# Attention's group weights spread by one fp32r matmul over high and low parts, in place of plain fp32

## The chip, the cores and the metric

The kernel runs on one core of a Trainium2 chip. The metric is the device time of one execution in microseconds, given as the median of several runs. A core has five engines that work beside each other: TensorE (PE in the profile; PEld is its weight load), VectorE (DVE), ScalarE (ACT), GpSimd (POOL) and SyncE (SP, which issues transfers). They wait for each other by semaphores.

## What is computed

One layer of an encoder runs on two request groups with shared weights, a prompt of 1024 tokens and a sample of 512. Three groups of attention heads with different dilations give three outputs and three softmax denominators per head; the outputs are merged by weights that are a softmax over the groups. Beside it stands a Fourier mixing, then gates, an output projection and an expert layer.

```python
wts = jax.nn.softmax(jnp.stack(lses, axis=0), axis=0)
att = jnp.sum(wts[..., None] * jnp.stack(outs, axis=0), axis=0)
four = fourier_mix(u)
mix = gates[:, :, 0] * (att @ w_attn_br[l]) + gates[:, :, 1] * (four @ w_four_br[l])
x = x + mix @ w_out[l]
x = x + expert_choice(rmsnorm(x, norm2_g[l]), ...)
```

Everything is float32. The large matmuls before and after this place are already done in fp32r with operands that are cut into a high and a low part, in three matmuls each.

## The kernel before

For each of the two request groups `s` the function `mixer(s)` runs as one block of the program, with one stream of instructions per engine in the order in which the code is written, then `gating(s)` as the next block; after both comes the loop over 16 experts. Engines meet at the end of each block.

In `mixer(s)` TensorE first projects and does the attention of the three head groups, unit by unit. The outputs stay transposed in `OT` (features on partitions, tokens along the row), scaled by each group's own denominator. Meanwhile the row maxima and denominators of every group go through DRAM (`store_stats`, `load_stats`) into `comb`, tokens on partitions. Near the end VectorE (`weights_before`, `weights_after`) makes the 3 x 4 weights per token, `wtmp`.

Then comes the Fourier stage, a loop over six channel groups `c` of 128. TensorE's order in one turn is `positions(c, 0)`, `over_channels(c - 1)`, `positions(c, 1)` and, for as many turns as there are items, `spread(c - 1)`. In the first turn `turn_weights` stands in the spread's place: it transposes `wtmp` so that the 12 weights of a token lie on 12 partitions. ScalarE copies that from PSUM to `WT` (L867), 512 tokens at a time, and also evicts the position sums (`sums`) and half of the channel results (`even_part`). VectorE's order in one turn is `fourier(c - 1)`, ten additions and subtractions on the channel results, and `merge(c - 1)`.

An item is a pair of heads and 512 tokens: four for the prompt, two for the sample. `spread(i)` (L712 to L721) is three matmuls, one per head group. Each multiplies a table of zeros and ones `sel` (12 rows by 128) with 512 columns of `WT` (12 rows), and so puts the weight of a token and head on the 64 partitions on which that head's features lie; the three results go to PSUM banks 5 to 7. `merge(i)` multiplies them with the three attention outputs and adds the products. `spread(0)` waits for ScalarE's copies (`a_ev`), each later one for the multiplications of the merge before it (`a_m`), since they read the same banks. `over_channels(c)` waits for the first six operations of `fourier(c - 1)` (`f_ab`). `positions` and `over_channels` use banks 0 to 3.

SP loads `sel` from the table `chan` (L566) between the load of the position table and that of the channel table (L569); all three count on `f_tab`, for which TensorE waits ahead of the Fourier stage. GpSimd has next to nothing in `mixer`: two memsets in the prompt's block. In `gating(s)` it loads the residual and scales it.

Of the kernel before, what the change touches and what calls it, by code (L numbers as in the profile page):

```python
# [27 lines left out]
F32 = mybir.dt.float32  # L28
F32R = mybir.dt.float32r
U32 = mybir.dt.uint32  # L30
ALU = mybir.AluOpType
ACT = mybir.ActivationFunctionType
AX = mybir.AxisListType

P = 128
# [5 lines left out]
CH = 512  # L41
NCH = TOKENS // CH
HD = 64
HEADS = 4
GROUPS = ((128, 1), (512, 4), (2048, 16))
NG = len(GROUPS)
# [15 lines left out]
AROW = GW + 2 * HEADS  # L62
TOEP = 384
KB = 1024

# [37 lines left out]
def channel_table():  # L105

    c = np.arange(P)
    angle = 2 * np.pi * ((c[:, None] * c[None, :]) % P) / P
    pick = np.zeros((P, NG, HEADS // 2, 2, HD))  # L110
    for g in range(NG):
        for h in range(HEADS):
            pick[g * HEADS + h, g, h // 2, h % 2] = 1.0
    return np.concatenate([np.cos(angle), np.sin(angle), pick.reshape(P, -1)], 1).astype(np.float32)

# [63 lines left out]
def encoder(nc, x, rel_bias, norm1_g, w_in, w_attn_br, w_four_br, w_gate, b_gate, w_out, norm2_g,  # L180
            w_router, w_eg, w_eu, w_ed, final_g, identity, one_hot, pos_prompt, pos_sample, chan, y):
    ctx = ExitStack()
    with ctx:
        ARENA = 16.125 * KB

        def at(name, kb, shape, dt=F32):

            return nc.alloc_sbuf_tensor_at(name, list(shape), dt, offset=int(ARENA + kb * KB))

        def sem(name):  # L190
            return ctx.enter_context(nc.semaphore(name))

        def sems(name, n):
# [67 lines left out]
        abcd = at("abcd", 154, [P, 4, CH // 2])  # L261
        chan_sb = at("chan_sb", 158, [P, 2, P])
        wtmp = at("wtmp", 159, [P, 480])
        WT = at("WT", 186, [NG * HEADS, 1024])
        sel = at("sel", 190, [NG * HEADS, 2 * NG, P])
        comb = at("comb", 193, [P, NG, 8, 2 * HEADS])

# [30 lines left out]
        h = at("h", 173, [P, 4, CAP])  # L299
# [9 lines left out]
        ps = ctx.enter_context(nc.psum_tensor("ps", [P, 8, 512], F32))  # L309
# [11 lines left out]
        n_T, n_high, n_cut = sem("n_T"), sem("n_high"), sem("n_cut")  # L321
# [7 lines left out]
        f_tab, f_e, f_eev, f_f, f_x, f_ab, f_out, f_zero = (sem(n) for n in (  # L329
            "f_tab", "f_e", "f_eev", "f_f", "f_x", "f_ab", "f_out", "f_zero"))  # L330
        a_w, a_exp, a_T, a_ev, a_b, a_m, a_f = (sem(n) for n in ("a_w", "a_exp", "a_T", "a_ev", "a_b", "a_m", "a_f"))
        r_top, r_idf, r_iT, r_fin = (sem(n) for n in ("r_top", "r_idf", "r_iT", "r_fin"))
        r_clear, r_pick, g2_ld, g2_T, r_wrz, r_wr = (sem(n) for n in ("r_clear", "r_pick", "g2_ld", "g2_T", "r_wrz", "r_wr"))

# [40 lines left out]
        def mixer(s):  # L375
            base, n = SEQS[s]
            nt, nch = n // P, n // CH
# [7 lines left out]
            x0 = sum(SEQS[r][1] // P for r in range(s))  # L385
# [3 lines left out]
            batch0 = sum(SEQS[r][1] // CH for r in range(s))  # L389
# [9 lines left out]
            def slot(p):  # L399

                for g in range(NG):
                    if 0 <= p - phase0[g] < U + 3:
                        return g, p - phase0[g]
                return None, None
# [4 lines left out]
            def evicted(p):  # L409

                done = sum(1 for q in range(p + 1) if by_dve(q) == by_dve(p))
                before = sum(1 for r in range(s) for t in TILES[r] if (t.kind in "VK") == by_dve(p))
                return (ev_d if by_dve(p) else ev_a), before + done
# [38 lines left out]
            def bias_of(g, t, h):  # L452
                if t.classes > 1:
                    return same[:, h, :]
                return band[:, g * HEADS + h, t.bias:t.bias + sum(w for _, w, _ in t.keys)]
# [24 lines left out]
            with nc.Block() as block:  # L480
                @block.sync
                def _(sp):
# [31 lines left out]
                    def store_stats(g):  # L514
                        sp.wait_ge(s_exp, 4 * (unit0 + U * (g + 1)))
                        r = classes_apart(s, g)
                        rows = statrows[g, base:base + n, :].rearrange("(i r) f -> r i f", r=r)
                        for i, t in enumerate(UNITS[s][g]):
                            sp.dma_start(rows[t.r, t.q0:t.q0 + P, :], rowstat[:, g, i, :]).then_inc(rs_st, 16)
# [43 lines left out]
                    block_done(9)  # L563
                    sp.wait_ge(s_max, 4 * (unit0 + len(units)))
                    sp.dma_start(tab[s][:, :, :], (pos_prompt, pos_sample)[s].rearrange("(t p) k -> p t k", p=P)).then_inc(f_tab, 16)
                    sp.dma_start(sel[:, :, :], chan[0:NG * HEADS, 2 * P:].rearrange("g (m c) -> g m c", c=P)).then_inc(f_tab, 16)  # L566
                    store_stats(NG - 1)
                    sp.wait_ge(o_mm, unit0 + len(units))
                    sp.dma_start(chan_sb[:, :, :], chan[:, 0:2 * P].rearrange("p (m c) -> p m c", c=P)).then_inc(f_tab, 16)  # L569
# [2 lines left out]
                @block.gpsimd  # L572
                def _(pool):
                    if s == 0:
                        pool.memset(relb[BUCKETS:BUCKETS + 1, :], NEG).then_inc(t_masked, 1)
                        pool.wait_ge(n_cut, nt)
                        pool.memset(wrg[:, :, E:2 * E], 0.0).then_inc(r_wrz, 1)

                @block.tensor
                def _(pe):  # L580
# [131 lines left out]
                    def spread(i):  # L712
                        hp, c = items[i]
                        if i == 0:
                            pe.wait_ge(a_ev, batch0 + nch)
                            pe.wait_ge(*evicted(len(tiles) - 1))
                        else:
                            pe.wait_ge(a_m, 3 * (it0 + i))
                        for g in range(NG):
                            mm = pe.matmul(ps[:, 5 + g, :], sel[:, 2 * g + hp, :], WT[:, c * CH:(c + 1) * CH], start=True, stop=True)  # L720
                        mm.then_inc(a_b, 1)  # L721

                    def turn_g2():
# [6 lines left out]
                    for p in range(len(tiles)):  # L730
# [8 lines left out]
                        g, j = slot(p)  # L739
# [21 lines left out]
                def _(act):  # L761
# [46 lines left out]
                    def sums(c, par):  # L808
                        act.wait_ge(f_e, da0 + 2 * c + par + 1)
                        if c >= 2:  # L810
                            act.wait_ge(f_f, 2 * (db0 + c - 1))
                        act.activation(eo[:, c % 2, par, 0:half], ps[:, par, 0:half], ACT.Copy).then_inc(f_eev, 1)

                    def even_part(c):
                        act.wait_ge(f_f, 2 * (db0 + c) + 1)
                        if c >= 2:
                            act.wait_ge(f_ab, 6 * (db0 + c - 1))
                        act.activation(xsb[:, c % 2, 0:half], ps[:, 2, 0:half], ACT.Copy).then_inc(f_x, 1)
# [12 lines left out]
                    for p in range(len(tiles)):  # L831
# [16 lines left out]
                        g, j = slot(p)  # L848
# [10 lines left out]
                    for c in range(F_GROUPS):  # L859
                        sums(c, 0)  # L860
                        if c:
                            even_part(c - 1)
                        sums(c, 1)
                        if c == 0:
                            for b in range(nch):
                                act.wait_ge(a_T, batch0 + b + 1)
                                act.activation(WT[:, b * CH:(b + 1) * CH], ps[0:NG * HEADS, 4 + b, :], ACT.Copy).then_inc(a_ev, 1)  # L867
                    even_part(F_GROUPS - 1)

                @block.vector  # L870
                def _(dve):
# [102 lines left out]
                    def merge(i):  # L974
                        hp, c = items[i]
                        cols = slice(c * CH, (c + 1) * CH)
                        to = FL[:, c, hp, :]
                        o = [OT[s][:, g, hp, cols] for g in range(NG)]
                        dve.wait_ge(a_b, it0 + i + 1)
                        dve.tensor_tensor(to, ps[:, 5, :], o[0], ALU.mult).then_inc(a_m, 1)  # L980
                        dve.tensor_tensor(o[1], ps[:, 6, :], o[1], ALU.mult).then_inc(a_m, 1)
                        dve.tensor_tensor(o[2], ps[:, 7, :], o[2], ALU.mult).then_inc(a_m, 1)
                        dve.wait_ge(a_m, 3 * (it0 + i + 1))
                        dve.tensor_tensor(to, to, o[1], ALU.add).then_inc(a_f, 1)
                        dve.wait_ge(a_f, 2 * (it0 + i) + 1)
                        dve.tensor_tensor(to, to, o[2], ALU.add).then_inc(a_f, 1)
# [39 lines left out]
                    for p in range(len(tiles)):  # L1026
# [15 lines left out]
                        g, j = slot(p)  # L1042
# [21 lines left out]
                        if p == len(tiles) - 2:  # L1064
                            weights_before()
                            weights_after()
                            for i in (2, 3):
                                dve.memset(abcd[:, i, 0:1], 0.0).then_inc(f_zero, 1)
                    dve.wait_ge(f_zero, 2 * (s + 1))
                    for c in range(F_GROUPS):  # L1070
                        if c:
                            fourier(c - 1)
                        if 0 <= c - 1 < len(items):
                            merge(c - 1)
# [35 lines left out]
        def gating(s):  # L1110
# [49 lines left out]
            with nc.Block() as block:  # L1160
# [260 lines left out]
                def _(dve):  # L1421
# [103 lines left out]
                    if s:  # L1525
# [8 lines left out]
                        dve.wait_ge(r_fin, 2)  # L1534

        mixer(0)
        gating(0)
        mixer(1)
        gating(1)

# [378 lines left out]
```

## Time and profile before

| | |
|---|---|
| time, median of three runs | 3124.96 us (3124.76 to 3126.41) |
| profiled execution | 3122.43 us |
| its span, first to last instruction | 3120.6 us |
| TensorE busy | 2973.2 us, 95% |
| VectorE busy | 1887.8 us, 60% |
| ScalarE busy | 1458.2 us, 47% |
| GpSimd busy | 167.5 us, 5% |
| mean granted clock of TensorE | 0.978 |

Busy times are shares of the span. A matmul's record runs until its modelled end, and the next starts before it, so the distance of two starts tells what a matmul costs in a row. A plain fp32 matmul stands in the trace as two records, an fp32r matmul as one.
### The profile page before, as it was taken

To read this page: it belongs to the slowest core of one execution; us is meant where nothing else is said; L and a number is where in the kernel's file an instruction comes from. 1 tells how busy PE (TensorE), PEld (TensorE's weight loads), DVE (VectorE), ACT (ScalarE), POOL (GpSimd) and SP (SyncE) were. 2 spreads that over 40 slices of the span, in tenths; PEclk is the share of its full clock that TensorE was granted. 3 is DMA by queue.
4 is the path that set the end of the run, shared out by engine and by line. 5 is a ranking of instruction groups with operands and counts; after the bars stand their busy time and mean duration, and the time that the engine had idled before them with its cause. 6 is when DMAs were issued, how large, how long until landed. Compare 5 with 4: busy or idle time off the path is not lost.

```text
span 3120.6 us, 44917 instructions
## 1 busy us (share of the span) xinstructions
PE 2973.2 (95%) x17588; PEld 2648.5 (85%) x17588; DVE 1887.8 (60%) x2703; ACT 1458.2 (47%) x1928; POOL 167.5 (5%) x177
## 2 busy tenths in 40 slices
PE   6999998999869999599999999999999999999997
PEld 6887957888658778499999999999999999999996
DVE  4322234444257643477777777778777777777776
ACT  3322313233323232355555556556555555655655
POOL 0000000001100000200000001100000000100000
PEclk9999999999989999799999999999999999999998
DMA  4221104335252033577777777777777777786876
GB/s 143 85 67 55 58 1 128 104 92 175 79 170 94 25 108 128 202 233 239 228 250 248 240 232 253 237 241 243 246 225 253 243 240 237 239 254 222 259 238 232
DMA packets 487556, 565.35 MB, mean 181 GB/s; under 512 B 23851, under 2 KB 398259, under 8 KB 487340
## 3 DMA queue, kind: packets, MB, share of 16 engines
q1 hardware_dynamic: 474748, 518.24, 50.9%
q0 software_dynamic: 12720, 45.88, 5.4%
q8 instruction: 63, 1.03, 0.1%
q14 instruction: 25, 0.20, 0.0%
HBM read 524.59 MB, written 39.47 MB: 181 GB/s over the span
## 4 chain that ended last, share of the span: by engine, by line
PE 57%; DVE 0%; DMA 0%; ACT 0%; issue 0%; POOL 0%; POOLq 0%; ACTq 0%; DVEq 0%
PE ps L1677 26%; PE ps L1679 12%; PE ps L1696 4%; PE ps L1700 4%; PE ps L1697 4%; PE ps L1698 4%; PE ps L1701 4%; PE ps L1660 0%; PE ps L1662 0%; DMA xgS<-normed,idx_inS 0%; DVE raw L1850 0%; ACT fsquare L1773 0%; POOL out_y_dram L1647 0%; DVE xsplit L1796 0%; DVE xgP L1874 0%
## 5 line engine op out<-in xcount | busy, mean ns | idle before, releaser
L1677 PE MATMUL ps<-xsplit,wh 128*128 128x384 f32 x4096 | 1168.3, 359 | 2.7 <-DVE xsplit L1796 2.7
L1679 PE MATMUL ps<-xsplit,wl 128*128 128x192 f32 x4096 | 1026.4, 251 | 0.0
L1789 DVE TENSOR_TENSOR wl<-raw,wh 128x2048 fp32r<-128x2048 f32 x384 | 876.5, 2283 | 92.0 <-ACT wh L1722 90.8
L1722 ACT ACTIVATE wh<-raw 128x2048 fp32r<-128x2048 f32 x384 | 733.9, 1912 | 312.3 <-PE ps L1701 297.9
L1679 PEld LDWEIGHTS ps<-xsplit,wl 128*128 128x128 f32 x4096 | 783.6, 191 | 0.6
L1677 PEld LDWEIGHTS ps<-xsplit,wh 128*128 128x128 f32 x4096 | 770.1, 188 | 3.5 <-issue 2.9
L1736 ACT ACTIVATE low<-ps 128x384 f32<-128x384 f32 x256 | 126.0, 492 | 435.0 <-PE ps L1679 435.0
L1805 DVE TENSOR_TENSOR gu<-ps,low 128x384 f32<-128x384 f32 x256 | 142.7, 557 | 220.8 <-ACT low L1736 220.8
L1427 DVE TENSOR_TENSOR plow<-praw,phigh 128x1024 fp32r<-128x1024 f32 x96 | 118.8, 1238 | 162.1 <-ACT phigh L1334 161.8
L1696 PE MATMUL ps<-wh,hsplit 128*128 128x512 f32 x512 | 201.3, 393 | 0.0
L1700 PE MATMUL ps<-wh,hsplit 128*128 128x512 f32 x512 | 199.6, 390 | 0.0
L1697 PE MATMUL ps<-wh,hsplit 128*128 128x512 f32 x512 | 199.5, 390 | 0.0
L1698 PE MATMUL ps<-wl,hsplit 128*128 128x512 f32 x512 | 199.4, 389 | 0.0
L1701 PE MATMUL ps<-wl,hsplit 128*128 128x512 f32 x512 | 199.4, 389 | 0.0
L632 PE MATMUL ps<-whigh,xh 128*128 128x256 f32 x576 | 169.1, 294 | 2.2 <-DVE xlo L897 2.2
L1211 PE MATMUL ps<-xh,phigh 128*128 128x512 f32 x384 | 152.2, 396 | 18.9 <-DVE plow L1427 18.9
L633 PE MATMUL ps<-wlow,xh 128*128 128x256 f32 x576 | 164.0, 285 | 0.0
L1334 ACT ACTIVATE phigh<-praw 128x1024 fp32r<-128x1024 f32 x96 | 101.2, 1055 | 134.0 <-DMA praw<-in_w_out_dram 59.8
L634 PE MATMUL ps<-whigh,xlo 128*128 128x256 f32 x576 | 163.8, 284 | 0.0
L1212 PE MATMUL ps<-xlo,phigh 128*128 128x512 f32 x384 | 151.1, 394 | 0.0
L1213 PE MATMUL ps<-xh,plow 128*128 128x512 f32 x384 | 151.0, 393 | 0.0
L1348 ACT ACTIVATE sig<-ps,bg 128x512 f32<-128x512 f32 x48 | 33.1, 690 | 190.8 <-PE ps L1213 190.8
(251 smaller groups left out, 4296.6 us busy)
## 6 DMA issues: line engine op xcount, KB each, us to landing
raw<-in_w_exp_gate_dram SPq DMA_DIRECT2D x128, 1024.0 KB, 5.4
raw<-in_w_exp_up_dram SPq DMA_DIRECT2D x128, 1024.0 KB, 7.8
raw<-in_w_exp_down_dram SPq DMA_DIRECT2D x128, 1024.0 KB, 7.0
wraw<-in_w_in_dram SPq DMA_DIRECT2D x24, 1024.0 KB, 5.3
praw<-in_w_gate_dram SPq DMA_DIRECT2D x96, 256.0 KB, 3.0
praw<-in_w_out_dram SPq DMA_DIRECT2D x48, 256.0 KB, 2.9
praw<-in_w_four_br_dram SPq DMA_DIRECT2D x24, 384.0 KB, 3.5
xres<-in_x_dram POOLq DMA_DIRECT2D x3, 2048.0 KB, 9.5
```

The costliest lines, as they stand in the source:

```text
L632: pe.matmul(bank, tokens(X, k), whigh[w][:, k, :], start=k == 0, stop=False)
L633: pe.matmul(bank, tokens(X, k), wlow[w][:, k, :], start=False, stop=False)
L634: mm = pe.matmul(bank, tokens(XL, k), whigh[w][:, k, :], start=False, stop=k == KT - 1)
L1677: pe.matmul(ps[:, bank, 0:2 * CAP], wh[:, q % AHEAD, tile], xsplit[:, k, :, :].rearrange("p s t -> p (s t)"), start=k == 0, stop=False)
L1679: mm = pe.matmul(ps[:, bank, CAP:2 * CAP], wl[:, q % AHEAD, tile], xsplit[:, k, 0, :], start=False, stop=k == KT - 1)
L1696: pe.matmul(prompt, hsplit[:, k, H_LOW], wh[:, q % AHEAD, cols], start=first, stop=False)
L1697: pe.matmul(prompt, hsplit[:, k, H_HIGH], wh[:, q % AHEAD, cols], start=False, stop=False)
L1698: pe.matmul(prompt, hsplit[:, k, H_HIGH], wl[:, q % AHEAD, cols], start=False, stop=end)
L1700: pe.matmul(sample, hsplit[:, k, H_SAMPLE], wh[:, q % AHEAD, cols], start=first, stop=False)
L1701: mm = pe.matmul(sample, hsplit[:, k, H_SAMPLE], wl[:, q % AHEAD, cols], start=False, stop=end)
L1722: act.activation(cut_part(wh, q), raw_part(q), ACT.Copy).then_inc(w_high, 1)
L1789: dve.tensor_tensor(cut_part(wl, q), raw_part(q), cut_part(wh, q).bitcast(F32), ALU.subtract).then_inc(w_cut, 1)
```

## The change

`WT` gets 44 rows in place of 12 and the type fp32r. ScalarE's copy writes the weights rounded to fp32r into rows 0 to 11; a new VectorE instruction per 512 tokens subtracts these from the weights in PSUM and writes the rest, rounded as well, into rows 32 to 43. The rows between are zeroed by a new memset on GpSimd. The table of zeros and ones gets the same pattern at rows 32 to 43 and is cast to fp32r by a new instruction on GpSimd, in place (`selr` lies where `sel` does). The three matmuls of a spread then add the high and the low part in one pass over 44 rows. Three semaphores are new: `a_zero` (ScalarE's first copy waits for the memset), `a_low` (the first spread waits for the subtractions) and `a_sel` (it waits for the cast).

```diff
+LOW_ROWS = 32
+WROWS = LOW_ROWS + NG * HEADS
...
-            pick[g * HEADS + h, g, h // 2, h % 2] = 1.0
+            for part in (0, LOW_ROWS):
+                pick[part + g * HEADS + h, g, h // 2, h % 2] = 1.0
...
-        WT = at("WT", 186, [NG * HEADS, 1024])
-        sel = at("sel", 190, [NG * HEADS, 2 * NG, P])
+        WT = at("WT", 186, [WROWS, 1024], F32R)
+        sel = at("sel", 190, [WROWS, 2 * NG, P])
+        selr = at("selr", 190, [WROWS, 2 * NG, P], F32R)
...
-                    sp.dma_start(sel[:, :, :], chan[0:NG * HEADS, 2 * P:].rearrange("g (m c) -> g m c", c=P)).then_inc(f_tab, 16)
+                    sp.dma_start(sel[:, :, :], chan[0:WROWS, 2 * P:].rearrange("g (m c) -> g m c", c=P)).then_inc(f_tab, 16)
...
-                        pool.wait_ge(n_cut, nt)
+                    pool.wait_ge(n_cut, x0 + nt)
+                    if s == 0:
                         pool.memset(wrg[:, :, E:2 * E], 0.0).then_inc(r_wrz, 1)
+                    pool.memset(WT[:, :].bitcast(F32), 0.0).then_inc(a_zero, 1)
+                    pool.wait_ge(f_tab, 16 * 3 * (s + 1))
+                    pool.tensor_copy(selr[:, :, :], sel[:, :, :]).then_inc(a_sel, 1)
...
                         if i == 0:
-                            pe.wait_ge(a_ev, batch0 + nch)
+                            pe.wait_ge(a_low, batch0 + nch)
+                            pe.wait_ge(a_sel, s + 1)
                             pe.wait_ge(*evicted(len(tiles) - 1))
...
-                            mm = pe.matmul(ps[:, 5 + g, :], sel[:, 2 * g + hp, :], WT[:, c * CH:(c + 1) * CH], start=True, stop=True)
+                            mm = pe.matmul(ps[:, 5 + g, :], selr[:, 2 * g + hp, :], WT[:, c * CH:(c + 1) * CH], start=True, stop=True)
...
                                 act.wait_ge(a_T, batch0 + b + 1)
-                                act.activation(WT[:, b * CH:(b + 1) * CH], ps[0:NG * HEADS, 4 + b, :], ACT.Copy).then_inc(a_ev, 1)
+                                if b == 0:
+                                    act.wait_ge(a_zero, s + 1)
+                                act.activation(WT[0:NG * HEADS, b * CH:(b + 1) * CH], ps[0:NG * HEADS, 4 + b, :], ACT.Copy).then_inc(a_ev, 1)
...
                     dve.wait_ge(f_zero, 2 * (s + 1))
+                    for b in range(nch):
+                        cols = slice(b * CH, (b + 1) * CH)
+                        dve.wait_ge(a_ev, batch0 + b + 1)
+                        dve.tensor_tensor(WT[LOW_ROWS:WROWS, cols], ps[0:NG * HEADS, 4 + b, :], WT[0:NG * HEADS, cols].bitcast(F32),
+                                          ALU.subtract).then_inc(a_low, 1)
```

The order of the other instructions stays. On VectorE, at the end of the prompt's attention, the kernel before goes from the weights (`wtmp`, then two small memsets) straight to the first step of `fourier`:

```order
L972 TENSOR_TENSOR wtmp<-wtmp 128x8x4 x3
L1068 MEMSET abcd 128x1 x2
L996 TENSOR_TENSOR abcd<-xsb,ps 128x256
L997 TENSOR_TENSOR abcd<-xsb,ps 128x256
L998 TENSOR_TENSOR abcd<-xsb,ps 128x255
```

The changed kernel has the two subtractions between them (its line numbers are higher by what was added):

```order
L984 TENSOR_TENSOR wtmp<-wtmp 128x8x4 x3
L1080 MEMSET abcd 128x1 x2
L1085 TENSOR_TENSOR WT<-ps,WT 12x512 x2
L1008 TENSOR_TENSOR abcd<-xsb,ps 128x256
L1009 TENSOR_TENSOR abcd<-xsb,ps 128x256
L1010 TENSOR_TENSOR abcd<-xsb,ps 128x255
```

So `fourier(0)` is now queued behind the subtractions, which wait for ScalarE's copies. On GpSimd, the start of the program up to the gating block's first loads, before:

```order
L575 MEMSET relb 1x12
L577 MEMSET wrg 128x8x16
L480 UNCONDITIONAL_BRANCH
L1183 UNCONDITIONAL_BRANCH
L1193 DMA xres_150<-in_x_dram 128x4x1024
```

and in the changed kernel:

```order
L580 MEMSET relb 1x12
L583 MEMSET wrg 128x8x16
L584 MEMSET WT 44x1024
L586 CAST selr<-sel 44x768
L485 UNCONDITIONAL_BRANCH
L1200 UNCONDITIONAL_BRANCH
L1210 DMA xres_151<-in_x_dram 128x4x1024
```

The memset and the cast stand ahead of the block's end; what follows on GpSimd belongs to the next block.

## Rows read from the trace of the kernel before

**Rows 1.** The timeline of TensorE in the prompt's Fourier stage (brackets: idle before).

```profile
414.93 2.84 PE L720 MATMUL ps<-WT,sel 12*128 12x512 f32 x6
417.70 3.70 PE L689 MATMUL ps<-tab,u 128*128 128x512 f32 x8
...
426.49 2.84 PE L720 MATMUL ps<-WT,sel 12*128 12x512 f32 x6
429.26 5.40 PE L689 MATMUL ps<-tab,u 128*128 128x512 f32 x8
```

**Rows 2.** The windows view: stretch, length, busy us by engine, granted clock, DMA.

```profile
429.26:434.50 5.24, 5.24 (x10) 2.22 (x10) 3.27 (x5) 0.00 (x0) 0.00 (x0) 0.67 0.00 0
...
454.00:459.30 5.30, 5.30 (x9) 2.20 (x9) 3.27 (x5) 0.00 (x0) 0.00 (x0) 0.68 0.00 0
...
467.20:480.00 12.80, 3.53 (x9) 2.74 (x9) 4.20 (x11) 1.06 (x1) 0.94 (x1) 0.66 0.65 209
...
1078.40:1081.60 3.20, 3.20 (x13) 2.84 (x13) 2.95 (x5) 0.77 (x2) 0.00 (x0) 0.58 0.00 0
```

**Rows 3.** The timeline of TensorE in the sample's Fourier stage.

```profile
1070.12 2.84 PE L720 MATMUL ps<-WT,sel 12*128 12x512 f32 x6
...
1083.72 0.39 PE L701 MATMUL ps<-eo,chan_sb 128*128 128x129 f32 x2
...
1086.34 0.39 PE L701 MATMUL ps<-eo,chan_sb 128*128 128x129 f32 x2
```

**Rows 4.** The timeline of VectorE in the sample's Fourier stage.

```profile
1069.46 0.29 DVE L996 TENSOR_TENSOR abcd<-xsb,ps 128x128 f32<-128x128 f32 x1 [5.71 <-PE ps L702]
...
1070.33 0.15 DVE L1001 TENSOR_TENSOR fl<-xsb,ps 128x1 f32<-128x1 f32 x1
...
1071.12 0.28 DVE L1006 TENSOR_TENSOR fl<-abcd 128x127 f32<-128x127 f32 x1
...
1078.58 0.69 DVE L980 TENSOR_TENSOR fl<-ps,OT 128x512 f32<-128x512 f32 x1 [0.40 <-PE ps L720]
...
1081.93 0.29 DVE L996 TENSOR_TENSOR abcd<-xsb,ps 128x128 f32<-128x128 f32 x1
```

**Rows 5.** The timeline of TensorE, fp32r matmuls of 33 and 128 rows.

```profile
60.62 0.34 PE L592 MATMUL ps<-hotr,rellow 33*128 33x384 f32 x1
60.80 0.33 PE L592 MATMUL ps<-hotr,relhigh 33*128 33x384 f32 x1
...
65.52 0.40 PE L621 MATMUL ps<-xlo,whigh 128*128 128x512 f32 x1
65.75 0.40 PE L622 MATMUL ps<-xh,wlow 128*128 128x512 f32 x1
```

**Rows 6.** The timeline where the prompt's Fourier stage ends and its gating begins.

```profile
470.00 0.42 DVE L1006 TENSOR_TENSOR fl<-abcd 128x255 f32<-128x255 f32 x1
...
470.70 2.04 SPq L1173 DMA_DIRECT2D praw<-in_w_gate_dram  x4
...
476.59 0.79 PE L1211 MATMUL ps<-xh,phigh 128*128 128x512 f32 x1 [9.27 <-DVE plow L1427]
```

**Rows 7.** The timeline of ScalarE's copy into WT and of VectorE's idle times.

```profile
368.44 2.29 DVE L433 TENSOR_TENSOR wlow<-wraw,whigh 128x2048 fp32r<-128x2048 f32 x1 [7.52 <-ACT whigh L429]
...
1062.31 0.34 DVE L963 TENSOR_TENSOR wtmp<-wtmp,comb 128x16 f32<-128x16 f32 x3 [7.85 <-ACT wtmp L858]
...
1067.61 0.59 ACT L867 ACTIVATE WT<-ps 12x512 f32<-12x512 f32 x1
```

**Rows 8.** The groups by line on GpSimd: busy us, mean ns of one.

```profile
L1202 POOL TENSOR_TENSOR xn<-xn,g 128x1024 f32<-128x1024 f32 x12 | 28.8, 2397 | 266.1 <-ACT xn L1359 266.0
...
L1187 POOL MEMSET affS<- 48x256 f32 x1 | 0.3, 305 | 370.2 <-PE ps L1213 370.2
...
L577 POOL MEMSET wrg<- 128x128 f32 x1 | 0.2, 205 | 59.1 <-DVE xlo L897 59.1
```

**Rows 9.** The line of the channel table's load: ns, first and last start.

```profile
L569 SPq DMA_DIRECT2D chan_sb<-c_chan_dram x2: 333/333/333, 360.3 to 1050.0; - x2
```

More of the change, by code:

```diff
@@ L331, in encoder @@
         a_w, a_exp, a_T, a_ev, a_b, a_m, a_f = (sem(n) for n in ("a_w", "a_exp", "a_T", "a_ev", "a_b", "a_m", "a_f"))
+        a_zero, a_low, a_sel = sem("a_zero"), sem("a_low"), sem("a_sel")
         r_top, r_idf, r_iT, r_fin = (sem(n) for n in ("r_top", "r_idf", "r_iT", "r_fin"))
```

## The prediction, on record before the kernel ran

> **What bounds the kernel now.** I read the windows view first (where TensorE runs without a pause and at which clock), then the timeline of TensorE through the two Fourier stages, then VectorE beside it, and last the small rows that price the new instructions. The change touches one place: the spread of the attention weights, six times three matmuls inside the Fourier stage of the prompt (four times, 398 to 467 us) and of the sample (twice, 1065 to 1090 us). Everything else in the 3120.6 us stays, so the question is what one spread costs on the path and how much of a shorter one comes out at the stage's end.
>
> In the prompt's stage TensorE has no idle time from 398.4 us until shortly before the last channel matmuls: the rows follow each other without a wait in brackets [rows 1]. A spread lasts from 414.93 to 417.70, 2.77 us, for three plain fp32 matmuls, and the trace has six records for them: each matmul is worked off as two. VectorE starts its merge only after it. The stage ends with VectorE's last Fourier addition at 470.00, and 0.70 us later SP issues the first load of the gating stage [rows 6]. Nothing in between is tied to an absolute time, so what TensorE saves here moves the rest of the program by the same amount.
>
> The windows show a second cost. In three stretches, each right behind a spread, the granted clock is low: 0.67 over 5.24 us, 0.68 over 5.30 us and 0.58 over 3.20 us [rows 2]. That is a fall from 2.4 to 1.2 GHz for a part of each stretch. The eight records of position matmuls behind the second spread take 5.40 us, those behind the first 3.70 [rows 1]. Before each of the three falls TensorE was busy all the time, with matmuls whose operands have 12 rows out of 128.
>
> In the sample's stage the position matmuls are half as long, and VectorE is nearly as late as TensorE: after the second spread it had waited only 0.40 us [rows 4].
>
> **The matmuls.** The nearest rows for a few-row fp32r matmul are those of the bias tables, 33 rows by 384 columns: starts at 60.62 and 60.80, 0.18 us apart. For 512 columns at 128 rows the starts are 65.52 and 65.75, 0.23 us apart [rows 5]. So row count does not matter much and 512 columns cost 0.23 us (0.18 scaled by 512/384 gives 0.24). Three of them are 0.69 us. The old spread's 2.77 us is about 0.2 over six records of 0.43 us, a cost of changing operands; I keep 0.1 of it. New spread: 0.79 us; saved: 2.77 - 0.79 = 1.98 us each. Bounds: with the whole 0.2 kept 1.88, with none 2.08.
>
> **The prompt's stage.** Four spreads give 4 x 1.98 = 7.9 us. I also take the two falls of the clock away: 5.24 x 0.33 = 1.73 and 5.30 x 0.32 = 1.70, together 3.4 us. The reason is from the rows: in the stage they stand only behind spreads, and the new spread is over in under a third of the time; and after a short run of few-row matmuls, the bias tables at 60.62, the later 512-column matmuls still start 0.23 us apart, the step of the full clock [rows 5]. What hides nothing here: VectorE needs a Fourier step and a merge per turn: the step covers twice the columns of the sample's 1.9 us [rows 4], so under 3.8, and the merge takes 3.35, together under 7.2 us, in a turn of TensorE that shrinks from 426.49 - 414.93 = 11.6 to 9.6 us [rows 1], so TensorE stays the bound. Sum for the prompt: 11.3 us. Bounds: 7.5 (falls stay, 1.88 each) and 11.7.
>
> **The sample's stage.** TensorE alone would save 2 x 1.98 = 4.0 us, and from the third fall 3.20 x 0.42 = 1.3 us, so that the channel matmuls that started at 1083.72 [rows 3] could start at 1078.4. They don't get there, since they wait for the first six additions of VectorE's third Fourier step. VectorE starts its first step at 1069.46, when the channel results are there, before the spread: unchanged. A step takes to 1071.12 + 0.28, so 1.9 us; a merge with the gap behind it 1081.93 - 1078.58 = 3.35 us; the six additions 1070.33 + 0.15 - 1069.46 = 1.0 us [rows 4]. With no waits: 1069.46 + 2 x 1.9 + 2 x 3.35 + 1.0 = 1081.0. So 1083.72 - 1081.0 = 2.7 us are saved, TensorE waits some 2.6 us there, and the rest of the stage follows as before. Upper bound 5.3, if VectorE could follow TensorE; lower bound about 0.1, if TensorE after its new wait runs its next turn, 1086.34 - 1083.72 = 2.6 us [rows 3], at half clock.
>
> **What is added.** VectorE: three subtractions of 12x512, PSUM and SBUF in, once per 512 tokens. The nearest row is the merge, 128x512, 0.69 us [rows 4]; fewer partitions don't make it longer. In the sample ScalarE's copy ends at 1067.61 + 0.59 = 1068.20 [rows 7], the subtraction at about 1068.9, VectorE's next work begins at 1069.46 [rows 4] and the spread at 1070.12 [rows 3]: hidden, with 0.5 us to spare. If that cover were gone, each would cost its 0.7 us. The Fourier step is queued behind it on VectorE, the spread behind the Fourier matmuls on TensorE. In the prompt the same stands several us before the next use.
>
> GpSimd: a memset of 44x1024 and a cast of 44x768 per group. Two memsets of 128 and 256 columns took 205 and 305 ns, 0.78 ns a column, which gives 0.9 us; the cast is bounded by that (0.7 us) and by the product of two 128x1024 tiles, 2.4 us or 2.3 ns a column (1.8 us) [rows 8]. I take the slow end. The cast starts after the load of the channel table, issued at 360.3 and 1050.0 [rows 9], and is needed at 414.93 and 1070.12. Even if VectorE is held for the whole of it, it is idle there: 7.52 us before 368.44 and 7.85 us before 1062.31 [rows 7]. GpSimd's queue has nothing behind it but the next stage. Cost nothing; bound 2 x 1.8 us. SP's load of the table grows from 12 to 44 rows, and lands in the same cover.
>
> **A rule against the rows.** The three falls stand behind busy TensorE, and none of the rows before them has an idle time in brackets [rows 1]. The Trainium skill's page "TensorE: Matmul & The Clock Gate", section "Part 1: The HAM clock gate", says that a monitor sets the clock by how busy the engine was. By that sentence a spread that keeps TensorE busy would not be the cause of a fall, and the falls would stay. The trace speaks against it so far, since the three stand right behind the 12-row matmuls [rows 2]. By it the time is that of the first rival.
>
> **Sum.** 11.3 + 2.7 = 14.0 us. The profiled execution took 3122.43 us (span 3120.6 and 1.8 around it), 2.5 us under the median of the three runs. Against it the sum gives 3108.4; against the median 3124.96, which the result is measured by, 3111.0 us.
>
> **Rivals.** First, the clock falls stay: the falls depend on something else in the stage, and only the shorter matmuls count. 7.9 + 2.7 = 10.6 us, 3114.4 us. For it: two of the three are behind the second and the fourth spread, so not each spread brings one. Against it: none stands anywhere but behind a spread.
>
> Second, the new wait in the sample costs the clock: TensorE pauses 2.6 us where it was busy, and the work behind it runs slowly. 11.3 + 0.1 to 11.3 + 1.5 us saved, 3112.2 to 3113.6. For it: behind the pause of 9.27 us before 476.59 the window's clock is 0.66 [rows 2, 6]. Against it: this pause is much shorter.
>
> Third, the change does not do what it says: with 44 rows and a rounded operand the matmul is still worked off as two slow records of 0.43 us, nothing is saved and the time is 3125. Against it are the single records of the bias tables [rows 5].
>
> Fourth, slower: GpSimd's cast to fp32r is worked off element by element, and every spread waits for it. In the sample it has 20 us between the load's issue and the spread, less the load itself, say 18; in the prompt over 50. To lose the 14 us and 6 more it has to last 38 us, 50 ns a column against 2.3 of the slowest row [rows 8]; at that the time is 3131 us. From 18 us on it takes from the gain.
>
> **How the numbers follow.** A measurement tells 0.2% (6.2 us) from no change, so faster is below 3118.7. The forecast has 0.60, with a range of its own of 3109 to 3113; the falls that stay 0.18; the clock lost in the sample 0.08; a larger gain, where VectorE follows TensorE in the sample (3108.4), 0.05; no effect 0.06; slower 0.03. Faster is 0.91 less 0.01 for a sum of small costs, 0.90; same 0.07; slower 0.03. The range of 3107 to 3116 takes in the first four cases with about 2 us of scatter at the low end, and leaves out about 0.1 beside their edges.
>
> **What would show it.** Of the changed kernel: 18 records for the spread in place of 36, 0.23 us apart, a spread of 0.8 us; the windows behind the spreads at 1.00; the prompt's stage shorter by 11 us and the sample's by 2.7, with a wait of TensorE of 2 to 3 us for VectorE's addition in the sample; VectorE's subtraction ending before its first Fourier addition; GpSimd's cast under 2 us and long over before the first spread. The prediction is wrong if the clock falls again at other places, if a spread waits for the cast or for the subtraction, or if gating does not start earlier by what the stage before it saved.

## The result, and the profile after

The changed kernel took 3109.86 us (median of five runs, 3108.06 to 3112.67) against 3125.65 us of the kernel before beside it (3124.76 to 3127.97). The medians differ by 15.8 us. The ratio, 0.9947 with a 95% interval of 0.9936 to 0.9958, makes it 16.6 us, between 13 and 20. The forecast was 3111.0 us and 14.0 us less, within the interval.

The profiled execution is the slowest of the five (3112.67 us). The head of its page:

```profile
span 3110.9 us, 44892 instructions
## 1 busy us (share of the span) xinstructions
PE 2961.8 (95%) x17570; PEld 2646.7 (85%) x17570; DVE 1890.7 (61%) x2706; ACT 1458.3 (47%) x1928; POOL 175.7 (6%) x181
```

TensorE has 18 records less, since three plain fp32 matmuls of a spread were six records and three fp32r matmuls are three. The timeline of TensorE in the prompt's Fourier stage, columns as in [rows 1], with the first and second spread and the position matmuls behind them:

```profile
416.59 0.96 PE L730 MATMUL ps<-WT,selr 44*128 44x512 f32 x3
417.48 3.70 PE L698 MATMUL ps<-tab,u 128*128 128x512 f32 x8
...
426.27 0.96 PE L730 MATMUL ps<-WT,selr 44*128 44x512 f32 x3
427.17 3.70 PE L698 MATMUL ps<-tab,u 128*128 128x512 f32 x8
```

A spread lasts from 416.59 to 417.48, 0.89 us in place of 2.77, and the eight records behind the second take 3.70 us where they took 5.40 [rows 1]. The windows behind the second and fourth spread, the places of the two low clocks of [rows 2], columns as there:

```profile
427.17:430.70 3.53, 3.53 (x9) 1.62 (x9) 3.27 (x5) 0.00 (x0) 0.00 (x0) 1.00 0.00 0
...
446.53:450.06 3.53, 3.53 (x9) 1.62 (x9) 3.27 (x5) 0.00 (x0) 0.00 (x0) 1.00 0.00 0
```

The granted clock is 1.00, so TensorE runs at 2.4 GHz in both stretches. The sample's stage, TensorE's second spread and the fourth channel matmuls:

```profile
1067.47 0.96 PE L730 MATMUL ps<-WT,selr 44*128 44x512 f32 x3
1068.36 1.13 PE L698 MATMUL ps<-tab,u 128*128 128x256 f32 x4
...
1070.29 1.89 PE L698 MATMUL ps<-tab,u 128*128 128x256 f32 x8
1074.42 0.46 PE L710 MATMUL ps<-eo,chan_sb 128*128 128x129 f32 x2 [2.24 <-DVE fl L1013]
```

The bracket is the forecast's new wait: 2.24 us for the sixth addition of VectorE's third Fourier step. And the additions, as timelines of VectorE and GpSimd give them:

```profile
1061.93 0.68 DVE L1085 TENSOR_TENSOR WT<-ps,WT 12x512 fp32r<-12x512 f32 x1 [4.54 <-ACT WT L879]
1063.07 0.29 DVE L1008 TENSOR_TENSOR abcd<-xsb,ps 128x128 f32<-128x128 f32 x1 [0.46 <-PE ps L711]
```

```profile
1045.89 0.82 POOL L586 CAST selr<-sel 44x768 fp32r<-44x768 f32 x1 [156.67 <-DMA chan_sb<-c_chan_dram]
```

The subtraction ends at 1062.61, VectorE waits 0.46 us more before its next work, and the cast of 0.82 us is over 17 us before the sample's first spread.

The stages can be compared by two starts each, the first position matmul and the first gating matmul behind the stage:

| us | before | after |
|---|---|---|
| start to prompt's stage | 398.42 | 400.08 |
| prompt's stage | 476.59 - 398.42 = 78.17 | 467.38 - 400.08 = 67.30 |
| between the stages | 588.58 | 591.42 |
| sample's stage | 1098.35 - 1065.17 = 33.18 | 1089.09 - 1058.80 = 30.29 |
| rest of the span | 2022.25 | 2021.81 |

The starts, in the kernel before and in the changed one:

```profile
398.42 7.10 PE L689 MATMUL ps<-tab,u 128*128 128x512 f32 x16 [0.56 <-ACT u L794]
...
1065.17 1.97 PE L689 MATMUL ps<-tab,u 128*128 128x256 f32 x8 [0.56 <-ACT u L794]
...
1098.35 0.79 PE L1211 MATMUL ps<-xh,phigh 128*128 128x512 f32 x1 [8.46 <-DVE plow L1427]
```

```profile
400.08 7.11 PE L698 MATMUL ps<-tab,u 128*128 128x512 f32 x16 [0.56 <-ACT u L804]
...
467.38 0.79 PE L1228 MATMUL ps<-xh,phigh 128*128 128x512 f32 x1 [9.30 <-DVE plow L1444]
...
1058.80 1.97 PE L698 MATMUL ps<-tab,u 128*128 128x256 f32 x8 [0.56 <-ACT u L804]
...
1089.09 0.80 PE L1228 MATMUL ps<-xh,phigh 128*128 128x512 f32 x1 [8.42 <-DVE plow L1444]
```

The before kernel's end of the prompt's stage, 476.59, is in [rows 6].

The stages gave 10.9 and 2.9 us, 13.8 together. The span fell by 9.7 only, since this execution lost 1.7 us ahead of the first stage and 2.8 between the two. The 2.8 us are time at a lower clock. All of them arise from the first projection matmuls of the sample's block on, which start some 5 us after a pause of TensorE of 29 us. The windows of the five microseconds from there, before and after:

```profile
884.85:889.85 5.00, 5.00 (x31) 5.00 (x32) 3.79 (x4) 0.00 (x0) 0.00 (x0) 0.71 0.72 219
```

```profile
875.44:880.44 5.00, 5.00 (x23) 5.00 (x24) 3.37 (x3) 0.00 (x0) 0.00 (x0) 0.50 0.73 221
```

The clock of the changed kernel's profile rose later, which is about half of the 2.8 us. The other half stands behind a wait of 2.71 us that TensorE has in both profiles, for weights that VectorE cuts. The first matmul behind the wait and the window from its start, before and after:

```profile
902.34 0.50 PE L620 MATMUL ps<-xh,whigh 128*128 128x512 f32 x1 [2.71 <-DVE wlow L433]
```

```profile
902.34:907.34 5.00, 5.00 (x22) 4.13 (x23) 4.56 (x4) 0.00 (x0) 0.00 (x0) 1.00 0.76 254
```

```profile
894.36 0.50 PE L629 MATMUL ps<-xh,whigh 128*128 128x512 f32 x1 [2.71 <-DVE wlow L438]
```

```profile
894.36:899.36 5.00, 5.00 (x15) 3.97 (x16) 4.55 (x4) 0.00 (x0) 0.00 (x0) 0.66 0.79 263
```

Behind this same wait the clock is below 1.00 in five of the ten profiles of this document (0.50 to 0.66 over five microseconds). Three of the five without a fall there are of kernels with the change's code between the stages, so the change alone does not bring it. Between the stages the eight profiles with that code need 588.3 to 591.4 us, the two of the kernel before 586.1 and 588.6.

### The profile page after: what moved, and what is told of

It reads as the page before. It is cut to its first block, busy times and chain, and to the rows that moved or that the text cites. A ratio compares the mean times of both kernels' runs of the same rounds, so it can differ in the third digit from the quotient of the medians.

```text
span 3110.9 us, 44892 instructions
## 1 busy us (share of the span) xinstructions
PE 2961.8 (95%) x17570; PEld 2646.7 (85%) x17570; DVE 1890.7 (61%) x2706; ACT 1458.3 (47%) x1928; POOL 175.7 (6%) x181
## 4 chain that ended last, share of the span: by engine, by line
PE 57%; DVE 0%; DMA 0%; ACT 0%; issue 0%; POOL 0%; POOLq 0%; ACTq 0%; DVEq 0%
PE ps L1694 26%; PE ps L1696 12%; PE ps L1713 4%; PE ps L1717 4%; PE ps L1714 4%; PE ps L1715 4%; PE ps L1718 4%; PE ps L1677 0%; PE ps L1679 0%; DMA xgS<-normed,idx_inS 0%; DVE raw L1867 0%; ACT fsquare L1790 0%; POOL out_y_dram L1664 0%; DVE xsplit L1813 0%; DVE xgP L1891 0%
```

## The experiments

### The low part left out: 12 rows, short

```diff
-                            mm = pe.matmul(ps[:, 5 + g, :], selr[:, 2 * g + hp, :], WT[:, c * CH:(c + 1) * CH], start=True, stop=True)
+                            mm = pe.matmul(ps[:, 5 + g, :], selr[0:NG * HEADS, 2 * g + hp, :], WT[0:NG * HEADS, c * CH:(c + 1) * CH], start=True, stop=True)
```

> The changed kernel with the spread's matmuls over the 12 high rows alone (the low part is still made, and left out of the sum). Theory, short spreads: the falls of the clock behind the spreads are gone in the changed kernel because a spread lasts 0.9 us in place of 2.8; then 12 rows in 0.9 us bring none either, TensorE's prompt stage (first position matmul to first gating matmul) stays at 67.3 us and the time at 3110 (3108 to 3113). Rival, rows: they are gone because 44 rows are read in place of 12; then falls stand again behind one to four of the prompt's spreads, the stage is 69 to 74 us and the time 3112 to 3116.

Measured: 3113.59 us, ratio 0.9958 (0.9941 to 0.9974). All four spreads of the prompt are followed by records of 3.70 us, the prompt's stage is 67.7 us. So in this execution the falls there are gone with 12 rows too when the spread is short, as the theory said. It was the fastest of four (3110.82 us). The median is above the 3108 to 3113 us of the theory and inside the rival's range, and whether the three slower executions had falls in the prompt no profile shows. The sample shows something else. Its timeline on TensorE:

```profile
1070.41 0.46 PE L710 MATMUL ps<-eo,chan_sb 128*128 128x129 f32 x2 [2.24 <-DVE fl L1013]
...
1071.85 3.10 PE L698 MATMUL ps<-tab,u 128*128 128x256 f32 x8
```

and the window from that wait to the next channel matmuls:

```profile
1070.41:1074.78 4.37, 4.37 (x16) 3.84 (x17) 2.69 (x14) 0.77 (x2) 0.00 (x0) 0.61 0.00 0
```

Behind the wait of 2.24 us the clock is 0.61 and eight records take 3.10 us in place of 1.89; the sample's stage is 32.0 us, 1.7 longer than the changed kernel's. That is the prediction's second rival. In the changed kernel's own profile, with the same wait, it did not happen (1.89 us, clock 1.00).

### Plain fp32 over 44 rows: long, more rows

```diff
-                            mm = pe.matmul(ps[:, 5 + g, :], selr[:, 2 * g + hp, :], WT[:, c * CH:(c + 1) * CH], start=True, stop=True)
+                            mm = pe.matmul(ps[:, 5 + g, :], selr[:, 2 * g + hp, :].bitcast(F32), WT[:, c * CH:(c + 1) * CH].bitcast(F32), start=True, stop=True)
```

> The changed kernel with the spread's matmuls in plain fp32 over the same 44 rows, so a spread is as long as before. Theory, short spreads: the falls are back behind two of the prompt's four spreads, the prompt's stage is 78 us and the time 3125 (3123 to 3127). Rival, rows: with 44 rows no fall, the stage is 78.2 - 3.4 = 74.8 us and the time 3121.5 (3119.5 to 3123). Either way the two halves of the gain separate: what is left against the changed kernel is the matmuls alone or the matmuls and the clock.

Measured: 3121.73 us, ratio 0.9983 (0.9973 to 0.9993). It came out as the rival said. TensorE's timeline behind the second spread:

```profile
430.05 2.84 PE L730 MATMUL ps<-WT,selr 44*128 44x512 f32 x6
432.82 3.70 PE L698 MATMUL ps<-tab,u 128*128 128x512 f32 x8
```

The spread is as long as before, 2.77 us, in six records, and none of the four has a fall behind it; the stage is 74.95 us. So length alone did not bring the falls. And this kernel separates the parts of the gain: the same matmul times as before and no falls is 5.3 us faster than the kernel before (2 to 8), and a stage of 74.95 against 67.30 leaves 7.65 us to the matmuls, 0.15 of it a longer wait ahead of gating (9.45 us against 9.30).

### fp32r over 44 rows, four times: long

```diff
-                        for g in range(NG):
+                        for g in [g for g in range(NG) for _ in range(4)]:
```

> The changed kernel with each of the spread's fp32r matmuls issued four times over the same bank, 12 in place of 3, so a spread lasts 12 x 0.23 + 0.2 = 3.0 us, 44 rows, fp32r. Theory, short spreads: falls stand again behind two or more of the prompt's spreads, the stage is 78 to 80 us, the time 3124 to 3127. Rival, rows or the plain fp32 form: no falls, the stage is 67.3 + 4 x 2.1 = 75.7 us and the time about 3118 to 3121.

Measured: 3125.82 us, ratio 0.9996 (0.9987 to 1.0006). The timeline of TensorE behind the second and third spread:

```profile
426.90 3.02 PE L730 MATMUL ps<-WT,selr 44*128 44x512 f32 x12
429.85 5.40 PE L698 MATMUL ps<-tab,u 128*128 128x512 f32 x8
...
440.34 3.03 PE L730 MATMUL ps<-WT,selr 44*128 44x512 f32 x12
443.30 3.70 PE L698 MATMUL ps<-tab,u 128*128 128x512 f32 x8
```

One fall of four in the prompt (stage 77.5 us) and one in the sample. Neither theory holds as it was put, though the time lies in the first one's range: there are fewer falls than with 12 rows and more than with plain fp32 over the same 44.

### fp32r over 12 rows, four times

The edit is that of the first and the third experiment together.

> The changed kernel with the fp32r matmuls over the 12 high rows alone (low part left out of the sum), each issued four times: a spread of 3.0 us, 12 rows. With 44 rows the same length had one fall in the prompt and one in the sample. Theory, both length and rows count: two to four falls in the prompt, the prompt's stage 79 to 82.5 us, the time 3126 to 3130. Rival, length alone: one fall as with 44 rows, 77.5 us and 3125.

Measured: 3130.55 us, ratio 1.0011 (1.0001 to 1.0020). The first and second spread of the prompt:

```profile
416.87 3.01 PE L730 MATMUL ps<-WT,selr 12*128 12x512 f32 x12
419.81 5.40 PE L698 MATMUL ps<-tab,u 128*128 128x512 f32 x8
...
430.30 3.01 PE L730 MATMUL ps<-WT,selr 12*128 12x512 f32 x12
433.23 5.40 PE L698 MATMUL ps<-tab,u 128*128 128x512 f32 x8
```

A third begins in the fourth spread itself, which lasts 3.17 us, and goes on behind it (5.15 us): three falls, stage 80.8 us, as the theory said that both length and rows count. The time agrees too: it is 4.7 us above the same length with 44 rows.

### The kernel before, once more

> The kernel before, profiled once more. Theory: where the falls stand changes from execution to execution; one to four behind the prompt's spreads, each 1.7 us on a stage of 74.8 us without any, so 76.5 to 81.6 us. Rival, they are tied to the second and the fourth spread: 78.2 us again, to 0.3 us.

One execution, 3121.94 us. The second and third spread, plain fp32 over 12 rows:

```profile
426.93 2.84 PE L720 MATMUL ps<-WT,sel 12*128 12x512 f32 x6
429.69 5.40 PE L689 MATMUL ps<-tab,u 128*128 128x512 f32 x8
...
440.18 2.84 PE L720 MATMUL ps<-WT,sel 12*128 12x512 f32 x6
442.95 5.40 PE L689 MATMUL ps<-tab,u 128*128 128x512 f32 x8
```

The fourth is followed by 5.40 us as well: three falls in place of two, a stage of 79.83 us, so the rival is wrong. Where the falls stand changes from one execution to the next.

### All additions, the old matmul

```diff
-        WT = at("WT", 186, [WROWS, 1024], F32R)
+        WT = at("WT", 186, [WROWS, 1024])
...
-                            mm = pe.matmul(ps[:, 5 + g, :], selr[:, 2 * g + hp, :], WT[:, c * CH:(c + 1) * CH], start=True, stop=True)
+                            mm = pe.matmul(ps[:, 5 + g, :], selr[0:NG * HEADS, 2 * g + hp, :].bitcast(F32), WT[0:NG * HEADS, c * CH:(c + 1) * CH], start=True, stop=True)
...
```

> All that the change adds (memset, larger table load, cast, subtractions, waits) with the spread's matmuls as before: plain fp32 over 12 rows. Theory of the prediction, the additions are hidden: both stages as in the kernel before (78.2 us and 33.2 us), the time equal to the kernel before within its scatter (3124 to 3127). Rival, they are on the path and the matmuls saved more than counted: up to 3.6 us longer, 3127 to 3130.

Measured: 3127.05 us, ratio 1.0000 (0.9990 to 1.0009). By the time the additions cost nothing, within 3 us either way; the stages tell it more closely. The windows behind the first and second spread:

```profile
420.19:425.43 5.24, 5.24 (x10) 2.22 (x9) 3.27 (x5) 0.00 (x0) 0.00 (x0) 0.67 0.00 0
433.45:436.99 3.54, 3.54 (x10) 1.63 (x9) 3.27 (x5) 0.00 (x0) 0.00 (x0) 1.00 0.00 0
```

Falls stand behind the first, third and fourth spread this time. The stage is 79.88 us, against 79.83 of the kernel before with three falls as well: 0.05 us for all additions in the prompt's stage. In the sample, where neither this kernel nor plain fp32 over 44 rows has a fall, the stage is 32.5 and 32.4 us.

The falls in the prompt, in one table (four spreads each; a stage is from the first position matmul to the first gating matmul). Every row but the first is one execution, and counts change between executions: the row of fp32r four times over 12 rows is the slowest of its ten, that of fp32r over 12 rows in 0.9 us the fastest of its four. The times of all executions support the table in two places, the 5.3 us of plain fp32 over 44 rows and the 4.7 us between 12 and 44 rows at four times.

| spread | rows, length | falls | stage, us |
|---|---|---|---|
| plain fp32, before, two profiles | 12, 2.77 us | 2 and 3 | 78.2 and 79.8 |
| plain fp32, all additions | 12, 2.77 us | 3 | 79.9 |
| fp32r, four times | 12, 2.9 us | 3 | 80.8 |
| fp32r, four times | 44, 2.9 us | 1 | 77.5 |
| plain fp32 | 44, 2.77 us | 0 | 74.95 |
| fp32r | 12, 0.9 us | 0 | 67.7 |
| fp32r, the change | 44, 0.9 us | 0 | 67.3 |

### The sample without the merge's last additions

```diff
                         dve.tensor_tensor(o[2], ps[:, 7, :], o[2], ALU.mult).then_inc(a_m, 1)
+                        if s:
+                            return
```

> The changed kernel without the last two additions of the merge in the sample (left out: the sample's attention is the first group's product alone). Theory, VectorE bounds the sample's stage: TensorE's wait of 2.24 us ahead of the fourth channel matmuls is gone, and the sample's stage (first position matmul to first gating matmul) falls from 30.3 to 28.1 us. Rival, the wait only moves (to ScalarE's copies or a fall of the clock): 29 to 30.5 us.

In the one execution the stage is 27.5 us (1083.89 - 1056.35), 0.6 under the 28.1 expected. The wait is gone: TensorE's channel matmuls follow the positions at once,

```profile
1067.76 1.89 PE L698 MATMUL ps<-tab,u 128*128 128x256 f32 x8
1069.49 0.39 PE L710 MATMUL ps<-eo,chan_sb 128*128 128x129 f32 x2
```

So VectorE bounds the sample's stage in the changed kernel, and 2.8 us less work on it is 2.7 us less in the stage.

### These additions on GpSimd

```diff
+                    for i, (hp, c) in enumerate(items if s else []):
+                        to = FL[:, c, hp, :]
+                        o = [OT[s][:, g, hp, c * CH:(c + 1) * CH] for g in range(NG)]
+                        pool.wait_ge(a_m, 3 * (it0 + i + 1))
+                        pool.tensor_tensor(to, to, o[1], ALU.add).then_inc(a_f, 1)
+                        pool.wait_ge(a_f, 2 * (it0 + i) + 1)
+                        pool.tensor_tensor(to, to, o[2], ALU.add).then_inc(a_f, 1)
```

VectorE leaves these additions out, as in the experiment before.

> The changed kernel with these two additions done by GpSimd in the sample, which is idle there. Theory: VectorE is free as in the kernel that leaves them out, the stage is 28.1 us and the time 2.2 us under the changed kernel's. Rival: GpSimd's additions of two SBUF tiles (about 1.2 us each by its product of 1024 columns in 2.4 us) hold VectorE's additions of two SBUF tiles beside them, and the stage stays at 29.5 to 31 us; single VectorE records of 0.28 us then last up to 1.2.

Measured: 3109.82 us, ratio 0.9944 (0.9927 to 0.9961), which can't be told from the changed kernel's 0.9947. The stage is 29.3 us, 1.0 less than the changed kernel's and 1.8 more than without the additions. VectorE's and GpSimd's timelines at the first merge:

```profile
1064.97 0.28 DVE L1025 TENSOR_TENSOR fl<-abcd 128x128 f32<-128x128 f32 x1
1065.17 1.35 DVE L1026 TENSOR_TENSOR fl<-abcd 128x127 f32<-128x127 f32 x1
1066.44 0.28 DVE L1027 TENSOR_TENSOR fl<-abcd 128x127 f32<-128x127 f32 x1
```

```profile
1063.62 1.27 POOL L591 TENSOR_TENSOR fl<-fl,OT 128x512 f32<-128x512 f32 x1 [20.26 <-DVE OT L1001]
1064.97 1.41 POOL L593 TENSOR_TENSOR fl<-fl,OT 128x512 f32<-128x512 f32 x1
```

A VectorE addition that otherwise takes 0.28 us takes 1.35 and ends as GpSimd's second addition ends. So VectorE loses most of what it was relieved of while it is held, and the stage keeps 1.0 of the 2.7 us. The rival's mechanism is there; the stage lies just below its range of 29.5 to 31 us, and its longest record, 1.35 us, just above the 1.2. The Trainium skill's page "SBUF — State Buffer", section "Who interferes with whom", says that a VectorE instruction with two SBUF inputs contends with a GpSimd instruction that reads SBUF, since both need the same read port; the row of 1.35 us agrees.

## Why the prediction was right, and where it was off

**The matmuls.** Right, with a small term off. The prediction took 0.69 us for three fp32r matmuls and kept 0.1 of the 0.2 us for changing operands; measured are 0.89 us, so all of the 0.2 stays, the pessimistic bound. Four times as many of these matmuls took 2.95 us (426.90 to 429.85), 0.23 us for each one more, so the 0.2 is paid once a spread; whether changing operands is its cause, as the prediction had it, no run tells. The saving is 2.77 - 0.89 = 1.88 us a spread, 7.5 us in the prompt; the two stages without a fall differ by 7.65, or 7.5 without the longer wait ahead of gating.

**The clock.** The step was right that the falls go, and the term was too small. The profile of before had two falls in the prompt, and the sum took 3.4 us for them; two further profiles of the old spread have three each. With 1.7 us a fall, that is 4.5 us on the mean of the three. With the 7.5 us of the matmuls and the 2.9 of the sample the sum is 14.9 us. This is the likeliest part of why more than 14.0 us was measured, though the interval holds both 14.0 and 14.9. The reason given was half of it. A short spread was enough (12 rows and 0.9 us: none in the prompt's stage), but so was the row count at plain fp32's length (44 rows and 2.77 us: none), where the length alone would have kept them. The first rival, that the falls have another cause and stay, fell.

**The sample.** Right in mechanism: TensorE waits for VectorE, 2.24 us where 2.6 were worked out. The stage lost 2.9 us, forecast 2.7. Of these 0.7 is the fall, as 32.5 us without one against 33.2 show, and some 2.1 to 2.2 are the matmuls. Leaving out VectorE's additions showed that VectorE is the bound. The second rival, a fall behind this wait, came true in one of two executions that were profiled with that wait, at a price of 1.7 us; the prediction's range for it was 1.2 to 2.6. That the changed kernel's own profile was spared is chance as far as the runs tell.

**What is added.** Right: 0.05 us in the prompt's stage. The subtraction took 0.68 us (0.69 assumed) and had 0.46 us to spare (0.5), the cast 0.82 us (0.7 to 1.8), the memset 0.95 us by the line's median (0.9).

**Not doing what it says, and slower.** Both fell: 18 records in place of 36, and a cast that no spread waited for.

**What stays open.** Why plain fp32 over 44 rows had no fall while fp32r over the same rows for 0.2 us longer had one was not tried further; with one profile each it may be chance. Why the clock falls behind a wait of 2.24 or 2.71 us in some executions and not in others, no run tells either.

## What to carry to other kernels

A short burst of TensorE instructions can cost more than its own time: look at the clock of the matmuls behind it, and in several executions, since the fall moves about. Waits of 2 to 3 us deserve the same look. When one engine's work in a loop with several limits is cut, work out from the other engines' rows where the next one will stop it, stage by stage; here that working gave 2.7 us of the 5.3 that TensorE alone would have saved, and 2.9 were measured. Work moved to an idle GpSimd can give back less than it takes off VectorE: here, where both read two SBUF tiles, it gave back 1.0 of 2.7 us.

## What was not expected of the hardware

TensorE's clock fell while it was busy, behind 2.77 us of matmuls with 12 rows: the granted clock was 0.67 over 5.24 us, that is partly 1.2 and partly 2.4 GHz, at 1.7 us a fall, two to three times in four. The Trainium skill's page "TensorE: Matmul & The Clock Gate", section "Part 1: The HAM clock gate", tells the clock by how busy the engine was; these falls came without any idle time ahead of them, and the one profile with plain fp32 over 44 rows at the same length has none (stage 74.95 us against 78.2 to 79.9), that with fp32r over 44 rows at 2.95 us one. What it is about the rows that the clock answers to, no run here tells.

Nor is a short wait safe: behind 2.24 us the clock fell in one of two profiles, behind 2.71 us in five of ten.
